# Softmax attention of a fused two-block kernel: scores of two heads issued in alternating row halves of the array, two steps ahead, both branches in one sequence

## The chip, the cores and the metric

The program runs on one core of a Trainium2 chip. Its time is the device time of one execution in microseconds (us); less is better. Three runs of the kernel before gave 1527.52, 1529.42 and 1529.79 us, median 1529.42 us. The profile is of one more execution.

## The reference

The reference computes two transformer-like blocks on one sequence of T = 512 tokens of width 1024, all in float32. The first block (pooling mixer, convolution, feed-forward) isn't touched. The second has an attention called NSA with 8 heads of 64 channels in 2 groups, so 4 heads (q = 0 to 3) share the keys and values of a group (g = 0, 1). It has three branches; the change is in two of them, the "selected" and the "window" branch. With 512 tokens, at most 8 blocks of 64 keys exist while 16 may be selected, and the window is as long as the sequence, so both are plain causal softmax attention over all earlier tokens, each with keys and values of its own:

```python
ss = einsum('bghqd,bgqnld->bghqnl', q_pos, ks)      # scores of the selected branch
p_s = masked_softmax(ss, m_s)                        # causal
o_s = einsum('bghqm,bgqmd->bghqd', p_s, vs)
sw = einsum('bghqd,bgkd->bghqk', q_pos, kwin)        # scores of the window branch
p_w = masked_softmax(sw, m_w)                        # causal
o_w = einsum('bghqk,bgkd->bghqd', p_w, vwin)
return gt[..., 0:1] * o_c + gt[..., 1:2] * o_s + gt[..., 2:3] * o_w
```

Beside it the block needs the gate of the NSA output, tanh of h @ (1024 columns of w_in_2), a full product that doesn't depend on the attention.

## The kernel before

The order of the instructions of each engine is written out by hand. Each engine runs its own list; semaphores order them. Products of the large matrices split every operand in a high and a low part (fp32r) and add three products: high by high, high by low, low by high. A block of 128 output columns is 8 x 3 = 24 matmuls of 128x128 by 128x512 into one of four PSUM banks G[0..3]. Four more banks M[0..3] serve everything else.

The stage of the change stands between the compressed branch (lines 770 to 816) and the product "branch2" (lines 888 to 895). It interleaves two things on TensorE:

- The attention. For each branch i (0, 1), query tile t (0 to 3, 128 queries each) and head q (0 to 3) there is one step, 32 in all, and a step has two halves, g = 0 and g = 1. `scores(step, g)` (lines 835 to 843) adds the causal mask by a bf16 matmul with the identity (L840), the earlier keys (L842, t times 128 columns, none at t = 0) and the diagonal keys (L843, 128 columns) into bank M[g]. Its operands lie in the rows 64g to 64g+63, so a score matmul uses half of the rows of the array. Each such f32 matmul appears in the trace as two matmul records. VectorE takes the row maximum (L1854) and negates it (L1856); ScalarE computes exp (L1304) into PB and the row sum; TensorE transposes the probabilities, t + 1 pieces (L850), into M[2]; VectorE copies them to PT[g] (L1864); TensorE multiplies by the values (L857) into M[3], which gathers all eight heads of a query tile. After four steps VectorE scales by the reciprocal sums (L1871 to L1876) and GpSimd adds the tile to OA (L2066).
- The gate product, 8 blocks = 192 matmuls (L830), cut in portions of two or three between the attention's pieces. ScalarE takes each block away with tanh (`a_out`, L1296) and splits the weights' high part (L959); GpSimd makes the low part (L2064).

The order on TensorE in a step of the kernel before is: transpose (g=0), scores of the next step (g=0), gate portion, transpose (g=1), values (g=0), scores of the next step (g=1), gate portion, values (g=1). The two branches are a Python loop over i; `done` (line 867) spreads 72 of each branch's 96 gate matmuls over its 16 steps, 12 stand ahead and 12 behind. The keys of a branch are copied by ScalarE to `k_now` (L1291, L1311) before its first scores.

`take(b)` makes TensorE wait until the bank M[b] was read for all earlier uses, `misc[b].wait` does the same without a new use, and `evac` does so for G.

Of the kernel before, what the change touches and what calls it, by code (L numbers as in the profile page):

```python
# [24 lines left out]
P = 128  # L25
T = 512
# [89 lines left out]
def build(nc, a, out):  # L116
# [4 lines left out]
    def at(name, shape, dt, kb):  # L121
        return nc.alloc_sbuf_tensor_at(name, [P] + shape, dt, offset=16512 + int(kb * KB))
# [172 lines left out]
    KNOW = at("k_now", [T], f32, R1 + 84)  # L295
# [14 lines left out]
    OUT_BANKS = M[0:3] + [G[(PH["fdown2"][2] + k) % 4] for k in (7, 4, 5, 6)] + M[0:1]  # L310

    read = [S(f"misc_read{i}") for i in range(4)]
    DVE_TILES, ACT_TILES = (0, 2, 4, 6, 7), (1, 3, 5)

    H2, F2 = 7 * KT, 4 * KT
# [106 lines left out]
    def _(pe):  # L422
# [394 lines left out]

        sM, _, mM, _ = PH["merge_a"]

        def gate_matmuls(i, first, count):  # L820

            for x in range(first, first + count):
                bl, kt, n = x // 24, x % 24 // 3, x % 3
                m, s = mM + bl + 4 * i, sM + bl // 2 + 2 * i
                if x % 48 == 0:
                    pe.wait_ge(S("lo_done"), s + 1)
                if x % 24 == 0:
                    pe.wait_ge(evac[m % 4], m // 4 + 1)
                w, y = ((hi_of, HHI), (hi_of, HLO), (lo_of, HHI))[n]
                mm = nc.tensor.matmul(G[m % 4][:], w(s)[:, kt, P * (bl % 2):P * (bl % 2) + P], y[:, kt, :],  # L830
                                      start=x % 24 == 0, stop=x % 24 == 23)
                if x % 24 == 23:
                    mm.then_inc(S("block_full"), 1)

        def scores(step, g):

            t, q = step // 4, step % 4
            bank, w = take(g), t * P
            qs = QT[64 * g:64 * g + 64, q, w:w + P]
            nc.tensor.matmul(bank[:, w:w + P], IDENTB[:], CAUSB[:], start=True, stop=False)  # L840
            if t:
                nc.tensor.matmul(bank[:, 0:w], qs, KNOW[64 * g:64 * g + 64, 0:w], start=False, stop=False)  # L842
            nc.tensor.matmul(bank[:, w:w + P], qs, KNOW[64 * g:64 * g + 64, w:w + P], start=False, stop=True).then_inc(S("scores_full"), 1)  # L843

        def transpose_probs(step, g):
            t, q = step // 4, step % 4
            misc[g].wait(pe)
# [5 lines left out]
        def values(i, step, g):  # L853
            t, q = step // 4, step % 4
# [7 lines left out]
        for i in range(2):  # L862
            pe.wait_ge(S("keys_moved"), i + 1)
            for g in range(2):
                scores(0, g)
            gate_matmuls(i, 0, 12)
            done = [12 + 72 * n // (8 * TT) for n in range(8 * TT + 1)]
            for step in range(4 * TT):
                for g in range(2):
                    transpose_probs(step, g)  # L870
                    if g:
                        if step % 4 == 0:
                            take(3)
                        values(i, step, 0)
                    if step < 4 * TT - 1:
                        scores(step + 1, g)
                    n = 2 * step + g
                    gate_matmuls(i, done[n], done[n + 1] - done[n])
                misc[2].wait(pe)
                values(i, step, 1)  # L880
            gate_matmuls(i, 84, 12)
        pe.wait_ge(S("oa_added"), 2 * TT + 1)
        for k in range(4):
            bank = take(k)
# [3 lines left out]
        s0, _, b0, _ = PH["branch2"]  # L888
        for k in range(4):
            misc[k].wait(pe)  # L890
        for j in range(4):
# [48 lines left out]
    def _(act):  # L940
# [20 lines left out]
        def full(m, i=0, per=0):  # L961
            act.wait_ge(S("block_full"), m + 1 + i * per)
# [323 lines left out]
        gate_out(7)  # L1286

        sM, _, mM, _ = PH["merge_a"]
        act.wait_ge(S("ropes_ready"), 2)
        act.wait_ge(S("windows_a"), 4)  # L1290
        A_(KNOW[:], KR[:, 0, :], ACT.Copy).then_inc(S("keys_moved"), 1)  # L1291
        for i in range(2):
            def a_out(bl):
                m = mM + bl
                full(m, i, 4)
                A_(GT[:, bl + 4 * i, :], G[m % 4][:], ACT.Tanh, scale=0.5).then_inc(evac[m % 4], 1)  # L1296

            for step in range(4 * TT):
                t, q = step // 4, step % 4
                w = (t + 1) * P  # L1300
                for g in range(2):
                    act.wait_ge(S("neg_ready"), 2 * step + g + 1 + 32 * i)
                    act.wait_ge(S("probs_T_full"), 2 * step + 1 + g + 32 * i)
                    A_(PB[q % 2][:, g, 0:w], M[g][:, 0:w], ACT.Exp, bias=NG[q % 2][:, g:g + 1],  # L1304
                       accum_out=SUM[t % 2][:, 4 * g + q:4 * g + q + 1]).then_inc(read[g], 1)
                if q == 0 and t % 2 == 0:
                    split_hi(sM + t // 2 + 1 + 2 * i)
                if q == 2 and t:
                    a_out(t - 1)
            act.wait_ge(S("keys_moved"), 1 + i)  # L1310
            A_(KNOW[:], KR[:, 1, :], ACT.Copy).then_inc(S("keys_moved"), 1)  # L1311
            a_out(3)
# [73 lines left out]
    def _(dve):  # L1386
# [457 lines left out]
        for t in range(TT):  # L1844
# [4 lines left out]
        for i in range(2):  # L1849

            def row_max(s, g):
                q = s % 4
                dve.wait_ge(S("scores_full"), 2 * s + g + 1 + 32 * i)
                step.inc(V.reduce_max(NM[q % 2][:, g:g + 1], M[g][:, 0:(s // 4 + 1) * P], AX.X))  # L1854
                step.wait(dve)
                V.tensor_scalar(NG[q % 2][:, g:g + 1], NM[q % 2][:, g:g + 1], -1.0, None, MUL).then_inc(S("neg_ready"), 1)  # L1856

            row_max(0, 0)
            row_max(0, 1)
            for s in range(4 * TT):  # L1860
                t, w = s // 4, (s // 4 + 1) * P
                for g in range(2):
                    dve.wait_ge(S("probs_T_full"), 4 + 2 * s + g + 1 + 32 * i)
                    V.tensor_copy(PT[g][:, 0:w], M[2][:, 0:w]).then_inc(read[2], 1)  # L1864
                    if s < 4 * TT - 1:
                        row_max(s + 1, g)
                if s % 4 < 3:
                    continue

                dve.wait_ge(S("pv_done"), 8 * (t + 1) + 32 * i)  # L1870
                step.inc(V.reciprocal(FS[:], SUM[t % 2][:]))  # L1871
                step.wait(dve)
                step.inc(V.tensor_tensor(FS[:], FS[:], GATES[:, t, 1 + i:24:3], MUL))
                step.wait(dve)
                dve.wait_ge(S("oa_added"), t + 1 + 4 * i)
                V.tensor_tensor(chunks(OTMP[:], HD), chunks(M[3][:], HD),  # L1876
                                FS[:].unsqueeze(2).broadcast_to([P, HEADS, HD]), MUL).then_inc(read[3], 1)
# [78 lines left out]
    def _(pool):  # L1956
# [101 lines left out]
        for i in range(2):  # L2058
            for t in range(TT):
                if t % 2 == 0:  # L2060
                    s = sM + t // 2 + 1 + 2 * i
                    pool.wait_ge(S("hi_done"), s + 1)
                    pool.wait_ge(S("lo_done"), s)
                    Q.tensor_tensor(lo_of(s)[:], raw_of(s)[:], f(hi_of(s)[:]), SUB).then_inc(S("lo_done"), 1)  # L2064
                pool.wait_ge(read[3], 17 + t + 1 + 4 * i)
# [30 lines left out]
```

## Time and profile before

| | |
|---|---|
| median of three runs | 1529.42 us (1527.52 to 1529.79) |
| profiled execution, its own time | 1527.95 us |
| its span (first to last instruction) | 1525.9 us |
| TensorE matmul busy | 1478.5 us, 97% |
| VectorE, ScalarE, GpSimd busy | 798.5, 510.5, 154.5 us |
| mean granted TensorE clock | 0.982 |
| first score matmul of the stage to first transpose of its result | 896.98 us to 1057.05 us |

Times within the execution are in us from the start of the span. A record of a matmul lasts longer than the array is held by it, since matmuls are pipelined; how long one holds the array is read from the start of one to the start of the next. PE is TensorE's matmuls, PEld its weight loads, DVE is VectorE, ACT ScalarE, POOL GpSimd.

### The profile page before, as it was taken

What the parts mean: (1) busy time and instruction counts of PE and PEld (TensorE: products, weight loads), DVE (VectorE), ACT (ScalarE), POOL (GpSimd) and SP (SyncE); (2) the same over time, 40 slices, a digit from 0 to 9 for tenths busy, and PEclk for the clock granted to TensorE, in tenths of its full rate; (3) what the DMA queues carried; (4) which work ended last, traced back from release to release, by engine and by line L of the source; (5) the groups of instructions that cost most, each with busy time, mean ns of one, the idle gap of its engine ahead of it and who ended that gap; (6) DMA issues with size and microseconds to landing.
All of it is one profiled execution on the core that took longest, in us unless ns stands there. A gap on an engine that the chain in (4) does not pass through costs nothing.

```text
span 1525.9 us, 17210 instructions
## 1 busy us (share of the span) xinstructions
PE 1478.5 (97%) x7202; PEld 1208.5 (79%) x7202; DVE 798.5 (52%) x1057; ACT 510.5 (33%) x688; POOL 154.5 (10%) x114
## 2 busy tenths in 40 slices
PE   5999999899999999899999999999999999999997
PEld 4888688688888888678877778787887888888886
DVE  5999673654233343483964555454545554535433
ACT  5223333543232222354533223332243232212214
POOL 0040013100000000200420211110220000000002
PEclk9999999999999999999999799999999999999999
DMA  5332225013323233312342010000222323232321
GB/s 156 111 111 84 82 83 165 29 60 107 101 93 107 86 109 98 111 57 89 84 120 76 28 56 29 28 29 26 73 95 83 111 84 110 86 108 86 108 83 56
DMA packets 138137, 129.54 MB, mean 85 GB/s; under 512 B 14581, under 2 KB 134636, under 8 KB 138060
## 3 DMA queue, kind: packets, MB, share of 16 engines
q1 hardware_dynamic: 135552, 124.27, 26.1%
q0 software_dynamic: 992, 3.47, 0.7%
q8 instruction: 57, 0.93, 0.3%
q10 hardware_dynamic: 1516, 0.69, 0.2%
q14 instruction: 20, 0.16, 0.0%
HBM read 126.32 MB, written 2.10 MB: 84 GB/s over the span
## 4 chain that ended last, share of the span: by engine, by line
PE 96%; DVE 2%; ACT 1%; DMA 1%; issue 0%; ACTq 0%; DVEq 0%
PE gemm L433 73%; PE gemm L830 4%; PE gemm L534 3%; PE misc L857 2%; PE misc L842 2%; PE misc L850 1%; PE gemm L573 1%; PE misc L843 1%; PE misc L684 1%; PE misc L773 1%; PE gemm L629 1%; DMA conv_rows<-in_conv_w 1%; PE gemm L584 0%; PE misc L489 0%; PE gemm L640 0%
## 5 line engine op out<-in xcount | busy, mean ns | idle before, releaser
L1401 DVE TENSOR_TENSOR w_lo<-w_raw,w_hi 128x2048 fp32r<-128x2048 f32 (+1 forms) x109 | 247.6, 2271 | 183.3 <-ACT w_hi L959 183.3
L433 PE MATMUL gemm<-h_hi,w_hi 128*128 128x512 f32 x864 | 341.3, 395 | 0.0
L433 PE MATMUL gemm<-h_hi,w_lo 128*128 128x512 f32 x864 | 337.7, 391 | 0.0
L433 PE MATMUL gemm<-h_lo,w_hi 128*128 128x512 f32 x864 | 337.7, 391 | 0.0
L959 ACT ACTIVATE w_hi<-w_raw 128x2048 fp32r<-128x2048 f32 (+1 forms) x113 | 213.9, 1892 | 142.8 <-PE gemm L433 139.5
L433 PEld LDWEIGHTS gemm<-h_hi,w_hi 128*128 128x128 f32 x864 | 163.3, 189 | 37.2 <-issue 2.7
L433 PEld LDWEIGHTS gemm<-h_lo,w_hi 128*128 128x128 f32 x864 | 163.3, 189 | 34.3 <-issue 1.0
L433 PEld LDWEIGHTS gemm<-h_hi,w_lo 128*128 128x128 f32 x864 | 163.0, 189 | 34.3
L433 PE MATMUL gemm<-n_hi,w_hi 128*128 128x512 f32 x352 | 137.4, 390 | 1.6 <-DVE n_lo L1891 1.6
L433 PE MATMUL gemm<-n_lo,w_hi 128*128 128x512 f32 x352 | 137.0, 389 | 0.0
L433 PE MATMUL gemm<-n_hi,w_lo 128*128 128x512 f32 x352 | 136.9, 389 | 0.0
L433 PE MATMUL gemm<-f_hi,w_hi 128*128 128x512 f32 x320 | 124.5, 389 | 0.0
L433 PE MATMUL gemm<-f_lo,w_hi 128*128 128x512 f32 x320 | 124.5, 389 | 0.0
L433 PE MATMUL gemm<-f_hi,w_lo 128*128 128x512 f32 x320 | 124.5, 389 | 0.0
L2009 POOL TENSOR_TENSOR sq_sum<-sq_sum,sq 128x512 f32<-128x512 f32 x28 | 39.1, 1397 | 725.2 <-ACT sq L1327 373.8
L1479 DVE SCALAR_TENSOR_TENSOR conv_out<-v_padded,conv_cols,conv_out 128x512 f32<-128x512 f32 x120 | 89.8, 808 | 0.5
L433 PEld LDWEIGHTS gemm<-n_hi,w_hi 128*128 128x128 f32 x352 | 66.1, 188 | 16.1 <-DVE n_lo L1891 2.3
L433 PEld LDWEIGHTS gemm<-n_hi,w_lo 128*128 128x128 f32 x352 | 66.1, 188 | 13.9
L433 PEld LDWEIGHTS gemm<-n_lo,w_hi 128*128 128x128 f32 x352 | 66.1, 188 | 13.5
L433 PEld LDWEIGHTS gemm<-f_hi,w_lo 128*128 128x128 f32 x320 | 60.1, 188 | 12.6
L433 PEld LDWEIGHTS gemm<-f_lo,w_hi 128*128 128x128 f32 x320 | 60.1, 188 | 12.5
L433 PEld LDWEIGHTS gemm<-f_hi,w_hi 128*128 128x128 f32 x320 | 60.1, 188 | 12.3
(393 smaller groups left out, 1882.6 us busy)
## 6 DMA issues: line engine op xcount, KB each, us to landing
w_raw<-in_w_in SPq DMA_DIRECT2D x62, 512.0 KB, 4.6
w_raw<-in_w_down SPq DMA_DIRECT2D x32, 512.0 KB, 4.1
w_raw<-in_w_up SPq DMA_DIRECT2D x28, 512.0 KB, 4.6
w_raw<-in_w_ffn_gate SPq DMA_DIRECT2D x22, 512.0 KB, 4.4
w_raw<-in_w_ffn_up SPq DMA_DIRECT2D x22, 512.0 KB, 4.5
w_raw<-in_w_ffn_down SPq DMA_DIRECT2D x16, 512.0 KB, 4.2
w_raw<-in_w_o SPq DMA_DIRECT2D x8, 512.0 KB, 4.1
w_raw<-in_w_out SPq DMA_DIRECT2D x8, 512.0 KB, 4.1
```

Source lines behind the costliest of these rows:

```text
L433: mm = nc.tensor.matmul(bank[:], w(s)[:, kt, col0:col0 + P], x(n), start=first, stop=last)
L534: mm = nc.tensor.matmul(G[m % 4][:], wide(w(s0 + j))[:, k, P * b:P * b + P], x[:, k, :], start=k == 0 and n == 0, stop=k == 3 and n == 2)
L573: nc.tensor.matmul(G[(m + b) % 4][:], w(s + b // 2)[:, k, P * (b % 2):P * (b % 2) + P], HHI[:, k, :], start=k == 0 and w is hi_of, stop=False)
L629: nc.tensor.matmul(G[m % 4][:], w(s)[:, k, c0:c0 + P], UHI[:, k, :], start=k == 0 and w is hi_of, stop=False)
L684: mm = nc.tensor.matmul(banks[q][:, cs], kl[rows, j, cs], ql[rows, j, cs], start=True, stop=True)
L830: mm = nc.tensor.matmul(G[m % 4][:], w(s)[:, kt, P * (bl % 2):P * (bl % 2) + P], y[:, kt, :], start=x % 24 == 0, stop=x % 24 == 23)
L842: nc.tensor.matmul(bank[:, 0:w], qs, KNOW[64 * g:64 * g + 64, 0:w], start=False, stop=False)
L857: mm = nc.tensor.matmul(M[3][:, hd * HD:(hd + 1) * HD], PT[g][:, kb * P:(kb + 1) * P], VT[:, i, kb, g * 64:g * 64 + 64], start=kb == 0, st ...
L959: nc.scalar.activation(part(hi_of(s), s), part(raw_of(s), s), ACT.Copy).then_inc(S("hi_done"), 1)
L1401: V.tensor_tensor(part(lo_of(s), s), part(raw_of(s), s), f(part(hi_of(s), s)), SUB).then_inc(S("lo_done"), 1)
L1479: ins = V.scalar_tensor_tensor(y, x, w, y, MUL, ADD)
L2009: Q.tensor_tensor(SQA[:], SQA[:], SQ[j % 2][:], ADD).then_inc(S("sq_added"), 1)
```

## The change

The score matmuls of both groups are issued by one call, alternating between the lower and the upper half of the rows. A step's two score banks alternate between M[0:2] and G[2:4], and the gate blocks use G[0] and G[1] alone. The scores of step s+2 are issued in step s (before: s+1). The 32 steps of both branches are one sequence, in which 12 gate matmuls stand ahead, 164 between and 16 behind. The copy of the keys to `k_now` is gone. VectorE negates both row maxima with one instruction; a new semaphore `exp_done` counts exps. The weight splits of the gate product move to the steps after which their blocks end.

TensorE:

```diff
-        def scores(step, g):
-            t, q = step // 4, step % 4
-            bank, w = take(g), t * P
-            qs = QT[64 * g:64 * g + 64, q, w:w + P]
-            nc.tensor.matmul(bank[:, w:w + P], IDENTB[:], CAUSB[:], start=True, stop=False)
-            if t:
-                nc.tensor.matmul(bank[:, 0:w], qs, KNOW[64 * g:64 * g + 64, 0:w], start=False, stop=False)
-            nc.tensor.matmul(bank[:, w:w + P], qs, KNOW[64 * g:64 * g + 64, w:w + P], start=False, stop=True).then_inc(S("scores_full"), 1)
+        def scores(step):
+            i, t, q = step // 16, step % 16 // 4, step % 4
+            banks, w = SCORE[step % 2], t * P
+            if step >= 2:
+                pe.wait_ge(S("exp_done"), 2 * step - 2)
+            for g in range(2):
+                nc.tensor.matmul(banks[g][:, w:w + P], IDENTB[:], CAUSB[:], start=True, stop=False)
+            if t:
+                for g in range(2):
+                    rows = slice(64 * g, 64 * g + 64)
+                    nc.tensor.matmul(banks[g][:, 0:w], QT[rows, q, w:w + P], KR[rows, i, 0:w], start=False, stop=False)
+            for g in range(2):
+                rows = slice(64 * g, 64 * g + 64)
+                nc.tensor.matmul(banks[g][:, w:w + P], QT[rows, q, w:w + P], KR[rows, i, w:w + P],
+                                 start=False, stop=True).then_inc(S("scores_full"), 1)
...
+        misc[0].wait(pe)
+        misc[1].wait(pe)
+        scores(0)
+        for b in range(mM - 4, mM):
+            if b % 4 >= 2:
+                pe.wait_ge(*evac_at(b))
+        scores(1)
+        gate_matmuls(0, GATE_DONE[0])
+        for step in range(STEPS):
+            transpose_probs(step, 0)
+            if step:
+                values(step - 1, 1)
+            gate_matmuls(GATE_DONE[2 * step], GATE_DONE[2 * step + 1])
+            transpose_probs(step, 1)
+            if step + 2 < STEPS:
+                scores(step + 2)
+            gate_matmuls(GATE_DONE[2 * step + 1], GATE_DONE[2 * step + 2])
+            if step % 4 == 0:
+                take(3)
+            values(step, 0)
+        misc[2].wait(pe)
+        values(STEPS - 1, 1)
+        gate_matmuls(GATE_DONE[2 * STEPS], 8 * 24)
```

ScalarE, VectorE and GpSimd:

```diff
+        for step in range(STEPS):
+            for g in range(2):
+                act.wait_ge(S("neg_ready"), step + 1)
+                if step >= 2:
+                    act.wait_ge(S("probs_T_full"), 2 * step + 1 + g)
+                A_(PB[q % 2][:, g, 0:w], SCORE[step % 2][g][:, 0:w], ACT.Exp, bias=NG[q % 2][:, g:g + 1],
+                   accum_out=SUM[t % 2][:, 4 * g + q:4 * g + q + 1]).then_inc(S("exp_done"), 1)
+            if step == 1:
+                split_hi(sM + 1)
+            for bl in range(8):
+                if step == BLOCK_STEP[bl] + 1:
+                    a_out(bl)
+                    if bl % 2:
+                        split_hi(sM + bl // 2 + 2)
...
+        row_max(0)
+        row_max(1)
+        for s in range(STEPS):
+            probs_copy(s, 0)
+            if s and s % 4 == 0:
+                scaled_values(s // 4 - 1)
+            probs_copy(s, 1)
+            if s + 2 < STEPS:
+                row_max(s + 2)
+        scaled_values(STEPS // 4 - 1)
...
+        merge_split_lo(sM + 1)
+        for step in range(STEPS):
+            for bl in (1, 3, 5):
+                if step == BLOCK_STEP[bl] + 1:
+                    merge_split_lo(sM + bl // 2 + 2)
```

## Rows read from the trace of the kernel before

**Rows 1.** The page: busy time by engine, and the chain by line.
```profile
PE 1478.5 (97%) x7202; PEld 1208.5 (79%) x7202; DVE 798.5 (52%) x1057; ACT 510.5 (33%) x688; POOL 154.5 (10%) x114
PE gemm L433 73%; PE gemm L830 4%; PE gemm L534 3%; PE misc L857 2%; PE misc L842 2%; PE misc L850 1%; PE gemm L573 1%; PE misc L843 1%; PE misc L684 1%; PE misc L773 1%; PE gemm L629 1%; DMA conv_rows<-in_conv_w 1%; PE gemm L584 0%; PE misc L489 0%; PE gemm L640 0%
```
**Rows 2.** Windows: busy time by engine over the whole stage.
```profile
core 0: us, PE busy (x) PEld busy (x) DVE busy (x) ACT busy (x) POOL busy (x), PEclk, DMA share, GB/s
896.90:1057.10 160.20, 159.09 (x962) 126.20 (x962) 80.82 (x217) 51.38 (x141) 28.33 (x12) 1.00 0.09 27
```
**Rows 3.** Chain of waits in the stage: start us, us, what.
```profile
984.30 0.42 PE misc L843 x2
984.72 0.66 PE gemm L830 x2
...
990.17 0.42 PE misc L842 x2
990.59 0.22 PE misc L843 x2
...
1006.09 0.63 PE misc L842 x2
...
1041.12 0.84 PE misc L842 x2
1041.95 0.22 PE misc L843 x2
1042.17 0.89 PE gemm L830 x3
1043.07 0.84 PE misc L857 x8
...
1047.46 0.84 PE misc L842 x2
```
**Rows 4.** Timeline, TensorE, 733 to 738: start us, us, what.
```profile
733.66 0.39 PE L433 MATMUL gemm<-h_lo,w_hi 128*128 128x512 f32 x1
733.89 0.39 PE L433 MATMUL gemm<-h_hi,w_lo 128*128 128x512 f32 x1
734.21 2.06 PE L684 MATMUL misc<-q_level_even,k_level_even 64*128 64x128 f32 x32
736.19 0.50 PE L433 MATMUL gemm<-h_hi,w_hi 128*128 128x512 f32 x1
736.53 0.39 PE L433 MATMUL gemm<-h_lo,w_hi 128*128 128x512 f32 x1
```
**Rows 5.** Timeline, idle weight loads at a branch's end and tile starts.
```profile
971.41 0.42 PEld L850 LDWEIGHTS misc<-ident,probs 128*128 128x128 f32 x4 [0.81 <-issue]
915.22 0.20 PEld L850 LDWEIGHTS misc<-ident,probs 128*128 128x128 f32 x2 [0.47 <-issue]
932.24 0.31 PEld L850 LDWEIGHTS misc<-ident,probs 128*128 128x128 f32 x3 [0.29 <-issue]
```
**Rows 6.** Timeline at the start of the stage.
```profile
896.98 0.22 PE L840 MATMUL misc<-causal,ident_b 128*128 128x128 bf16 x1
897.75 0.10 PEld L840 LDWEIGHTS misc<-causal,ident_b 128*128 128x128 bf16 x1 [0.33 <-DVE oa_tokens L1847]
```
**Rows 7.** Timeline: copy at t=0, then maximum, negation and exp at t=3.
```profile
981.14 0.27 PE L850 MATMUL misc<-ident,probs 128*128 128x128 f32 x1
981.45 0.29 DVE L1864 COPY probs_T<-misc 128x128 f32<-128x128 f32 x1 [2.56 <-PE misc L850]
...
1042.21 0.69 DVE L1854 TENSOR_REDUCE row_max<-misc 128x1 f32<-128x512 f32 x1 [1.26 <-PE misc L843]
1042.94 0.15 DVE L1856 TENSOR_SCALAR neg_max<-row_max 128x1 f32<-128x1 f32 x1
1043.12 0.69 ACT L1304 ACTIVATE probs<-misc,neg_max 128x512 f32<-128x512 f32 x1 [2.28 <-DVE neg_max L1856]
```
**Rows 8.** Clock elsewhere (windows), and TensorE's wait behind the stage (timeline).
```profile
733.00:738.00 5.00, 5.00 (x46) 4.10 (x45) 5.00 (x6) 3.15 (x6) 1.91 (x2) 1.00 0.01 3
764.00:770.00 6.00, 5.06 (x47) 4.20 (x47) 6.00 (x7) 3.38 (x6) 1.96 (x3) 1.00 0.17 34
882.00:885.00 3.00, 3.00 (x25) 2.86 (x26) 0.48 (x1) 0.00 (x0) 0.00 (x0) 0.50 0.03 5
1061.21 0.47 PE L433 MATMUL gemm<-oa_hi,w_hi 128*128 128x512 f32 x1 [2.26 <-DVE oa_lo L1880]
1062.00:1066.00 4.00, 4.00 (x12) 3.19 (x11) 2.45 (x2) 0.00 (x0) 0.00 (x0) 0.58 0.18 46
```

More of the change, by code:

```diff
@@ L294, in build @@
     KC = at("k_cmp", [32], f32, R1 + 65.625)
-    KNOW = at("k_now", [T], f32, R1 + 84)
     PC, PCT = at("p_cmp", [TT, HEADS, 32], f32, SB), at("p_cmp_T", [2 * TT, P], f32, SB + 4)
@@ L312, in build @@
     read = [S(f"misc_read{i}") for i in range(4)]
+    STEPS = 8 * TT
+    SCORE = [M[0:2], G[2:4]]
+    GATE_FIRST, GATE_LAST = 12, 16
+    GATE_DONE = [GATE_FIRST + (8 * 24 - GATE_FIRST - GATE_LAST) * n // (2 * STEPS) for n in range(2 * STEPS + 1)]
+    BLOCK_STEP = [next((n // 2 for n in range(2 * STEPS) if GATE_DONE[n + 1] >= 24 * (bl + 1)), STEPS) for bl in range(8)]
     DVE_TILES, ACT_TILES = (0, 2, 4, 6, 7), (1, 3, 5)
@@ L818, in _, with gate_matmuls @@
         sM, _, mM, _ = PH["merge_a"]
-        def gate_matmuls(i, first, count):
-            for x in range(first, first + count):
+        def gate_matmuls(first, last):
+            for x in range(first, last):
                 bl, kt, n = x // 24, x % 24 // 3, x % 3
-                m, s = mM + bl + 4 * i, sM + bl // 2 + 2 * i
+                m, s = mM + bl, sM + bl // 2
                 if x % 48 == 0:
@@ L827, in gate_matmuls @@
                 if x % 24 == 0:
-                    pe.wait_ge(evac[m % 4], m // 4 + 1)
+                    if bl < 2:
+                        for b in range(mM - 4, mM):
+                            if b % 4 == bl:
+                                pe.wait_ge(*evac_at(b))
+                    else:
+                        pe.wait_ge(*evac_at(m - 2))
                 w, y = ((hi_of, HHI), (hi_of, HLO), (lo_of, HHI))[n]
-                mm = nc.tensor.matmul(G[m % 4][:], w(s)[:, kt, P * (bl % 2):P * (bl % 2) + P], y[:, kt, :],
+                mm = nc.tensor.matmul(G[bl % 2][:], w(s)[:, kt, P * (bl % 2):P * (bl % 2) + P], y[:, kt, :],
                                       start=x % 24 == 0, stop=x % 24 == 23)
@@ L833, in gate_matmuls @@
                     mm.then_inc(S("block_full"), 1)
-        def scores(step, g):
-            t, q = step // 4, step % 4
-            bank, w = take(g), t * P
-            qs = QT[64 * g:64 * g + 64, q, w:w + P]
-            nc.tensor.matmul(bank[:, w:w + P], IDENTB[:], CAUSB[:], start=True, stop=False)
-            if t:
-                nc.tensor.matmul(bank[:, 0:w], qs, KNOW[64 * g:64 * g + 64, 0:w], start=False, stop=False)
-            nc.tensor.matmul(bank[:, w:w + P], qs, KNOW[64 * g:64 * g + 64, w:w + P], start=False, stop=True).then_inc(S("scores_full"), 1)
+        def scores(step):
[5 more added lines that the diff above has]
+                nc.tensor.matmul(banks[g][:, w:w + P], IDENTB[:], CAUSB[:], start=True, stop=False)
+            if t:
+                for g in range(2):
[5 more added lines that the diff above has]
+                                 start=False, stop=True).then_inc(S("scores_full"), 1)
         def transpose_probs(step, g):
-            t, q = step // 4, step % 4
-            misc[g].wait(pe)
+            t, q = step % 16 // 4, step % 4
+            pe.wait_ge(S("exp_done"), 2 * step + g + 1)
             bank = take(2)
@@ L851, in transpose_probs, with values @@
             mm.then_inc(S("probs_T_full"), 1)
-        def values(i, step, g):
-            t, q = step // 4, step % 4
+        def values(step, g):
+            i, t, q = step // 16, step % 16 // 4, step % 4
             hd = 4 * g + q
@@ L861, in _ @@
         pe.wait_ge(S("ropes_ready"), 6)
[L862 to L881, printed above, removed]
+        misc[0].wait(pe)
+        misc[1].wait(pe)
+        scores(0)
+        for b in range(mM - 4, mM):
+            if b % 4 >= 2:
+                pe.wait_ge(*evac_at(b))
+        scores(1)
[15 more added lines that the diff above has]
+        gate_matmuls(GATE_DONE[2 * STEPS], 8 * 24)
         pe.wait_ge(S("oa_added"), 2 * TT + 1)
@@ L890, in _ @@
             misc[k].wait(pe)
+        for bl in (6, 7):
+            pe.wait_ge(*evac_at(mM + bl))
         for j in range(4):
@@ L1288, in _, with a_out @@
         sM, _, mM, _ = PH["merge_a"]
[L1289 to L1312, printed above, removed]
+        def a_out(bl):
+            full(mM + bl)
+            A_(GT[:, bl, :], G[bl % 2][:], ACT.Tanh, scale=0.5).then_inc(evac[(mM + bl) % 4], 1)
+        for step in range(STEPS):
+            t, q = step % 16 // 4, step % 4
+            w = (t + 1) * P
+            for g in range(2):
[11 more added lines that the diff above has]
+                        split_hi(sM + bl // 2 + 2)
+        for bl in range(8):
+            if BLOCK_STEP[bl] + 1 >= STEPS:
+                a_out(bl)
         for k in range(4):
@@ L1848, in _ @@
                             FC[:, 8 * t:8 * t + 8].unsqueeze(2).broadcast_to([P, HEADS, HD]), MUL).then_inc(read[b], 1)
[L1849 to L1877, printed above, removed]
@@ new lines, in row_max, with probs_copy @@
+        def row_max(s):
+            w = (s % 16 // 4 + 1) * P
+            for g in range(2):
+                dve.wait_ge(S("scores_full"), 2 * s + g + 1)
+                step.inc(V.reduce_max(NM[s % 2][:, g:g + 1], SCORE[s % 2][g][:, 0:w], AX.X))
+            step.wait(dve)
+            V.tensor_scalar(NG[s % 2][:], NM[s % 2][:], -1.0, None, MUL).then_inc(S("neg_ready"), 1)
+        def probs_copy(s, g):
+            w = (s % 16 // 4 + 1) * P
+            dve.wait_ge(S("probs_T_full"), 4 + 2 * s + g + 1)
+            V.tensor_copy(PT[g][:, 0:w], M[2][:, 0:w]).then_inc(read[2], 1)
@@ new lines, in scaled_values @@
+        def scaled_values(n):
+            i, t = n // TT, n % TT
+            dve.wait_ge(S("pv_done"), 8 * (n + 1))
+            step.inc(V.reciprocal(FS[:], SUM[t % 2][:]))
+            step.wait(dve)
+            step.inc(V.tensor_tensor(FS[:], FS[:], GATES[:, t, 1 + i:24:3], MUL))
+            step.wait(dve)
+            dve.wait_ge(S("oa_added"), n + 1)
+            V.tensor_tensor(chunks(OTMP[:], HD), chunks(M[3][:], HD),
+                            FS[:].unsqueeze(2).broadcast_to([P, HEADS, HD]), MUL).then_inc(read[3], 1)
@@ L2057, in _, with merge_split_lo @@
         sM = PH["merge_a"][0]
[L2058 to L2065, printed above, removed]
+        def merge_split_lo(s):
+            pool.wait_ge(S("hi_done"), s + 1)
+            pool.wait_ge(S("lo_done"), s)
+            Q.tensor_tensor(lo_of(s)[:], raw_of(s)[:], f(hi_of(s)[:]), SUB).then_inc(S("lo_done"), 1)
+        merge_split_lo(sM + 1)
[3 more added lines that the diff above has]
+                    merge_split_lo(sM + bl // 2 + 2)
+            if step % 4 == 3:
+                n = step // 4
+                t = n % TT
+                pool.wait_ge(read[3], 17 + n + 1)
                 Q.tensor_tensor(OA[:, t, :], OA[:, t, :], OTMP[:], ADD).then_inc(S("oa_added"), 1)
```

## The prediction

> **What bounds the kernel now.** I read the page first, then the windows over the stage that the diff touches, then the chain of waits inside it, then single stretches of the timeline. The page shows TensorE 97% busy, and nearly all of the chain is TensorE [rows 1], so time comes off only where TensorE's own work shrinks. The stage reads the same: of the 160.2 us from its first score to the first transpose behind it TensorE is busy 159.1, VectorE 80.8, ScalarE 51.4, GpSimd 28.3, at the full granted clock (1.00 in the window, the 2.4 GHz level) [rows 2]. So I price the stage in time during which the array is held, and then ask whether the new order leaves it waiting.
>
> The chain tells what a score call costs. Its two L842 records take 0.42, 0.63 and 0.84 us at 128, 256 and 384 columns, its L843 records (128 columns) 0.22 us when they come behind L842 and 0.42 us when, at t = 0, they come first [rows 3]. So 128 columns of f32 scores cost 0.21 to 0.22 us, and whichever comes first pays another 0.20 us: the change from the mask matmul, which uses all rows, to half of the rows. Going back costs the same. A gate matmul holds the array 0.23 us (733.66 to 733.89 [rows 4]), two of them 0.45 and three 0.68, but behind a score call the chain shows 0.66 and 0.89 [rows 3]: 0.20 us again. A score call thus costs (t + 1) x 0.215 + 0.40 us beside its mask matmul, and there are 64 calls, 16 for each t.
>
> **The change part by part.**
>
> Switches. The pair of groups goes in and out of the half-row arrangement once for a step instead of twice: 32 round trips fewer at 0.40 us, 12.8 us. Bounds: 0 if the array drained between the two groups, and 12.8. The stretch at 734 shows no drain inside 32 alternating records, so I take 12.8.
>
> Columns. All score calls together have 16 x (1 + 2 + 3 + 4) = 160 units of 128 columns, 160 x 0.215 = 34.4 us. What do they cost when the halves alternate? L684 does this already: 32 records, which are 16 matmuls of 64 rows by 128 columns, alternating between lower and upper rows and between two banks. The gate-like matmul ahead starts at 733.89 and holds the array to 734.12; the second one behind starts at 736.53, so the first one computed from about 736.30 on. Between lie 2.18 us [rows 4]; less 0.40 for the two switches they are 1.78 us, 0.111 a matmul against 0.215 alone. Two heads side by side cost barely more than one. Bounds for 160 units: 0 (no overlap) and 17.2 us (half of all). By the L684 row it is 160 x 0.104 = 16.6; part of the 0.111 is a fixed cost of a record that a 384-column one pays once, so I take 17.0 us.
>
> At this place a rule of the Trainium skill speaks against me. "TensorE: Matmul & The Clock Gate", section "What overlaps and what doesn't" in Part 3, says that matmuls start and end strictly in program order. Then the second record of group 0 would hold up group 1, and the pair would take more than one group's time; what that would give is the second rival below. "TensorEngine Tiling (Array Packing)", sections Theoretical Speedup and Key Properties, states up to twice the speed at 64 rows and a drain at a change of mode; with that the trace agrees, by 0.111 against 0.215 us and by the 0.20 us of a switch.
>
> Mask, transposes, values, gate matmuls: same counts (64, 160 records, 320 records, 192). Their neighbours are permuted, but each step has as many places as before where a short matmul precedes a load that it can't hide. I take 0; the bounds are 32 x 0.06 = 2 us either way (one load of 0.11 less the 0.05 of a short matmul beside it, once a step).
>
> Stalls that go. Before, the last step of a branch has no scores to put between its transposes, and the copy of PT holds TensorE up: the weight loads idle 0.81 us [rows 5], in which the last gate matmul still runs 0.23, so some 0.58 us, twice. Where a tile begins, VectorE's scaling sits ahead of a copy: idle loads of 0.47 and 0.29 us, 0.24 and 0.06 net, twice each [rows 5]. Sum 1.76 us. In the new order values(step - 1, 1), 16 x 0.06 to 0.84 us, and the gate portion lie between the two transposes in every step, and the scaling has a whole step to finish, so I count all of it gained, 1.8 us; bounds 0 and 1.8.
>
> The start. Before, the first score call ran at 896.98, inside a time in which TensorE then waited for VectorE to read M[1] (idle 0.33 us to 897.75) [rows 6]. Now scores(0) waits for both banks and starts at 897.75, so a call that was hidden is exposed: 0.4 us lost (bounds 0 and 0.8).
>
> Key copies on ScalarE (two) are off the path, as ScalarE is a third busy; 0, and at most the 0.6 us each that a copy takes.
>
> New waits. TensorE's order now is T(s,0), V(s-1,1), gates, T(s,1), S(s+2), gates, V(s,0), with T transposes, V values, S scores. (a) T(s,1) waits for the copy of T(s,0). At t = 0 the transpose starts at 981.14 and the copy ends 0.60 us later [rows 7]; with some 0.14 us for the release that is 0.74. TensorE has 0.11 (transpose) + 0.22 (values) + 2 x 0.23 = 0.79 us to do. At t = 3 it is 0.44 + 0.2 + 0.69 + 0.14 = 1.47 against 0.44 + 0.84 + 0.45 = 1.73. It fits, by 0.05 us at t = 0, if VectorE is free. (b) VectorE is in row_max(s+1) ahead of that copy: from the end of the scores two maxima and a negation, at t = 3 2 x 0.69 + 0.15 + gaps [rows 7] = 1.7 us, while TensorE has 0.20 + 0.58 + 0.84 + 0.44 + 0.2 = 2.3 us until the copy can start. At t = 0 it is 0.9 against 1.3. (c) exp: the negation now needs both heads. From the scores' end to the second exp's end at t = 3 1.7 + 2 x 0.8 = 3.3 us, while T(s,0) comes a step and a half later; a step at t = 3 takes 6.3 us before (1041.12 to 1047.46 [rows 3]) and some 5.1 after. At t = 0 some 2 us against 3. Only a weight split on ScalarE (1.9 us, with a tanh 2.5) in the t = 0 steps of the second branch can eat that. (d) A gate block waits for the tanh of the block two before, whole steps earlier; the weight parts come 8 steps ahead of use. (e) The end: VectorE's and GpSimd's last work on the tile takes 2.8 us, 16 gate matmuls hold TensorE 3.6 us; no wait, as before. I put 0.6 us for (a) to (c) together; bounds 0 and 10 (the third rival).
>
> Sum against the profiled execution: -12.8 - 17.0 - 1.8 + 0.4 + 0.6 = -30.6 us, so 1527.95 - 30.6 = 1497.4 there (span 1495.3). The median of the runs is 1.47 us above the profiled execution, so 1498.8 us is the forecast for the median. The stage goes from 160 to 129.5 us.
>
> Behind the stage TensorE waits 2.26 us for VectorE, and then the clock falls: 0.58 over the next 4 us [rows 8], worth 1.7 us. With everything 30 us earlier this fall may go or come at another wait; the new wait of some 1.2 us at the start is between one of 0.94 us without a fall (inside 764 to 770, clock 1.00 [rows 8]) and this one. So 1.7 us either way, twice at most.
>
> **The rivals.**
>
> 1. Overlap shared out worse for wide matmuls: the row at 734 has 128 columns and start=True; here they are up to 384 wide and add to a bank. With no overlap at all for L842 (its 96 of 160 units), 96 x 0.107 = 10.3 us are lost: 1509 us. For it: no wide pair is in the trace. Against it: nothing in the row depends on width.
>
> 2. Strict order of starts (the rule above), as a mechanism here: each f32 matmul is two records, a and b; a0, b0, a1, b1 run with only b0 beside a1, and b1 beside the next a0. In units of one 128-column record the pair takes 3, 5, 8 and 11 at t = 0 to 3 against 4, 8, 12 and 16 before: 13 records of 0.108 us saved, 8 times, 11.2 instead of 17.0 us, so 1504.6 us. Against it: in a long alternation both orders give nearly 0.11 a matmul, and the 1.78 us are nearer to 16 than to 17 record times, but one record is all that separates them.
>
> 3. The softmax becomes the bound: VectorE, serving copy, maxima and copy in strict order, gets to each first copy one maximum late, 0.29 to 0.69 us, less the slack of (a). Some 0.3 us in each of 32 steps is 10 us: 1509 us. For it: the slack of 0.05 us at t = 0. Against it: VectorE has 80.8 us of work for 129.5 us.
>
> 4. The other side: the clock. The granted clock was 0.50 at 882 to 885 while TensorE was 100% busy with 64-row matmuls [rows 8]. If the paired scores let it fall through the stage, every us of array time counts twice; the saving is used up once 30.6 us of the 129.5 run at 1.2 GHz, and with half of the stage at that level the time is 1498.8 + 65 = 1564 us. Slower from a quarter of the stage on. Against it: those matmuls are 31 columns wide, while the 128-column pairs at 734 ran at clock 1.00 [rows 8], and here gate matmuls of full size stand between all pairs.
>
> 5. The change doesn't do what it says: the two heads don't run at the same time and only switches and stalls go: 1498.8 + 17.0 = 1515.8 us. Rows 4 exclude it nearly.
>
> **How the numbers follow.** The forecast 0.68 (its own range 1495 to 1503: 2 us for the neighbours, 1.7 for the clock, 1 for stalls); strict order 0.12; wide matmuls overlap worse 0.05; softmax late 0.09; no overlap 0.03; clock 0.02; something else 0.01. Eight in ten need the forecast's range and most of the cases up to 1509: 1494 to 1509. A measurement of this kernel tells 0.2%, 3 us, from no change. All cases but the clock and the unknown lie at least 13 us below: faster 0.97, same 0.01, slower 0.02.
>
> **What would show it.** Right: in the stage each score pair takes (t + 1) x 0.22 + 0.40 us in the chain, with two records starting within some 0.01 us of each other; a t = 3 step of 5.1 us; 129 to 131 us from first score to first transpose of OA; no idle time ahead of the transposes (L850). Wrong: score pairs of 3, 5, 8, 11 records (rival 2), DVE copies as what ended TensorE's idle time (rival 3), a granted clock under 0.95 in the stage (rival 4), or a change of more than 2 us elsewhere in the span.

## The result and the profile after

The changed kernel takes 1512.12 us in the median of four runs (1511.92 to 1514.10), the kernel before 1528.47 us in its four; the ratio is 0.9901, 95% interval 0.9878 to 0.9924. It is faster by some 16 us, where 30.6 us were forecast, and 1512 us lies above the range of 1494 to 1509 us. Ratios are taken over executions in the usual state; all are, except for two of the five of e3 below.

The page of the profile after (an execution of 1514.1 us, span 1512.0) still shows TensorE busy nearly throughout, but one new name stands in the chain:

```profile
PE 1455.8 (96%) x7202; PEld 1195.8 (79%) x7202; DVE 802.8 (53%) x1025; ACT 506.4 (33%) x685; POOL 153.8 (10%) x114
PE 94%; DVE 3%; ACT 1%; DMA 1%; issue 0%; ACTq 0%; DVEq 0%
PE gemm L437 74%; PE gemm L839 3%; PE gemm L538 3%; PE misc L873 2%; PE misc L866 1%; PE gemm L577 1%; PE misc L688 1%; PE gemm L633 1%; PE misc L777 1%; DMA conv_rows<-in_conv_w 1%; DVE neg_max L1876 1%; PE misc L855 1%; PE gemm L855 1%; PE gemm L588 0%; PE misc L493 0%
```

A negation of two numbers per row is 1% of the span. The window over the stage answers to [rows 2]:

```profile
core 0: us, PE busy (x) PEld busy (x) DVE busy (x) ACT busy (x) POOL busy (x), PEclk, DMA share, GB/s
899.40:1043.30 143.90, 135.60 (x961) 113.10 (x962) 84.42 (x184) 47.14 (x139) 28.28 (x12) 0.96 0.09 30
```

The stage (first mask matmul to first transpose of OA) fell from 160.1 to 143.8 us; 129.5 were forecast. TensorE is idle for 8.3 us of it and its mean clock is 0.96. Measured in this way the stage leaves out a wait that is new: TensorE now stands idle for 0.88 us ahead of its first mask matmul, at the wait for both banks. The gain at this place is thus some 15.4 us, and these two executions show none elsewhere: behind the stage both take 468.8 us, and the one after is already 1.6 us later at the first L688 (L684 before), long ahead of the change. Where nothing disturbs it, a step is as forecast. The chain at t = 3 (start us, us, what) answers to [rows 3]:

```profile
1023.35 0.85 PE misc L855 x4
1024.20 0.22 PE misc L858 x4
1024.42 0.66 PE gemm L839 x2
...
1028.49 0.85 PE gemm L855 x4
```

Four records, two heads, take the 0.85 us that two records of one head took; a step takes 1028.49 - 1023.35 = 5.14 us (6.34 before, 5.1 forecast).

Nearly all of the missing time is in four places. The first, as a timeline (start us, us, engine, line, what, idle before):

```profile
904.27 4.53 POOL L2091 TENSOR_TENSOR w_lo<-w_raw,w_hi 128x2048 fp32r<-128x2048 f32 x1 [44.27 <-ACT w_hi L980]
905.16 0.49 DVE L1874 TENSOR_REDUCE row_max<-misc 128x1 f32<-128x128 f32 x2 [0.24 <-PE misc L858]
905.68 3.14 DVE L1876 TENSOR_SCALAR neg_max<-row_max 128x2 f32<-128x2 f32 x1
908.74 0.28 DVE L1882 COPY probs_T<-misc 128x128 f32<-128x128 f32 x1
909.16 0.30 PE L866 MATMUL misc<-ident,probs 128*128 128x128 f32 x1 [2.16 <-DVE probs_T L1882]
```

GpSimd's weight split runs from 904.27 to 908.80. The negation begins 1.4 us into it and ends at 908.82, 0.02 us behind it. The copy that TensorE needs is queued behind the negation, and TensorE stands idle for 2.16 us. The maximum ahead of it, which reads PSUM, and copies out of PSUM during the split took their usual 0.25 to 0.29 us. The same happens at the other three splits (two of them shown):

```profile
935.35 4.52 POOL L2091 TENSOR_TENSOR w_lo<-w_raw,w_hi 128x2048 fp32r<-128x2048 f32 x1
935.71 4.18 DVE L1876 TENSOR_SCALAR neg_max<-row_max 128x2 f32<-128x2 f32 x1
...
1012.63 4.54 POOL L2091 TENSOR_TENSOR w_lo<-w_raw,w_hi 128x2048 fp32r<-128x2048 f32 x1 [6.67 <-ACT w_hi L980]
1015.29 1.90 DVE L1876 TENSOR_SCALAR neg_max<-row_max 128x2 f32<-128x2 f32 x1
```

A fifth negation waited for another GpSimd instruction, the addition to OA:

```profile
975.56 1.29 POOL L2102 TENSOR_TENSOR oa_tokens<-oa_tokens,o_scaled 128x512 f32<-128x512 f32 x1 [17.95 <-DVE o_scaled L1893]
976.10 0.77 DVE L1876 TENSOR_SCALAR neg_max<-row_max 128x2 f32<-128x2 f32 x1
```

It too ends 0.03 us behind it, but so short a wait costs TensorE nothing that the trace shows. The others do: the idle times ahead of L866 are 2.16, 2.89, 2.32 and 0.89 us, 8.3 together. Behind each of the first three the granted clock falls to the 1.2 GHz level for 3.4 us. In windows, behind the first and between that and the second:

```profile
910.80:914.30 3.50, 3.50 (x20) 2.72 (x19) 0.66 (x3) 1.37 (x5) 0.00 (x0) 0.51 0.77 264
914.30:935.00 20.70, 20.70 (x157) 17.32 (x158) 13.20 (x37) 8.87 (x26) 2.16 (x2) 1.00 0.00 1
```

Each such fall costs half of its length, 1.7 us, so 5.1 us. Idle and clock make 13.4 us of the 14.3 that the stage is above the forecast (15.2 with the wait ahead of it).

### The profile page after: what moved, and what is told of

The parts are those of the page before. It is cut to its first block, busy times and chain, and to the rows that moved or that the text cites. A ratio compares the mean times of both kernels' runs of the same rounds, so it can differ in the third digit from the quotient of the medians.

```text
span 1512.0 us, 17171 instructions
## 1 busy us (share of the span) xinstructions
PE 1455.8 (96%) x7202; PEld 1195.8 (79%) x7202; DVE 802.8 (53%) x1025; ACT 506.4 (33%) x685; POOL 153.8 (10%) x114
## 4 chain that ended last, share of the span: by engine, by line
PE 94%; DVE 3%; ACT 1%; DMA 1%; issue 0%; ACTq 0%; DVEq 0%
PE gemm L437 74%; PE gemm L839 3%; PE gemm L538 3%; PE misc L873 2%; PE misc L866 1%; PE gemm L577 1%; PE misc L688 1%; PE gemm L633 1%; PE misc L777 1%; DMA conv_rows<-in_conv_w 1%; DVE neg_max L1876 1%; PE misc L855 1%; PE gemm L855 1%; PE gemm L588 0%; PE misc L493 0%
## 5 line engine op out<-in xcount | busy, mean ns | idle before, releaser
L437 PEld LDWEIGHTS gemm<-n_lo,w_hi 128*128 128x128 f32 x352 | 66.1, 188 | 13.5
```

What stands on the lines that cost most here:

```text
L437: mm = nc.tensor.matmul(bank[:], w(s)[:, kt, col0:col0 + P], x(n), start=first, stop=last)
```

## The experiments

**One-column negations (e1).** This takes away the suspected cause and little else: VectorE has one instruction more in a step, and the exp of group 0 may start one negation sooner.

```diff
-            V.tensor_scalar(NG[s % 2][:], NM[s % 2][:], -1.0, None, MUL).then_inc(S("neg_ready"), 1)
+            for g in range(2):
+                V.tensor_scalar(NG[s % 2][:, g:g + 1], NM[s % 2][:, g:g + 1], -1.0, None, MUL).then_inc(S("neg_ready"), 1)
...
-                act.wait_ge(S("neg_ready"), step + 1)
+                act.wait_ge(S("neg_ready"), 2 * step + g + 1)
```

> The changed kernel with the negation of the row maxima as two instructions of 128x1, as before the change, instead of one of 128x2. Theory (shared way to the memory): a two-column negation is held up while GpSimd runs its 4.5 us weight split, a one-column one is not. Then all negations take 0.15 to 0.2 us, TensorE's idle times of 2.16, 2.89, 2.32 and 0.89 us ahead of transposes go, and with them the three falls of the clock inside the stage (1.7 us each): the stage takes 130 to 131 us instead of 143.8, the time is 1498.7 us (1496 to 1501), ratio to the kernel before 0.980. Rival A (any VectorE instruction at that place waits for GpSimd, or the moved splits themselves do it): 4 to 8 one-column negations still last over 1 us and the time stays near 1512. Rival B (the clock falls because half-row matmuls count as little work): the idle times go but the falls stay, some 1504 us.

Measured: 1498.57 us median (1492.46 to 1500.13), against 1527.08 of the kernel before in the same series, ratio 0.9807 (0.9783 to 0.9832). The instructions of the negation and of the split in e1, by their lines (duration ns min/median/max):

```profile
L1877 DVE TENSOR_SCALAR neg_max<-row_max x64: 142/149/155, 894.4 to 1011.0; 128x1 f32<-128x1 f32 x64
L2092 POOL TENSOR_TENSOR w_lo<-w_raw,w_hi x4: 4547/4553/4562, 898.0 to 993.8; 128x2048 fp32r<-128x2048 f32 x4
```

No negation lasts over 0.155 us though the splits are as long as before, and one pair runs inside a split:

```profile
898.02 4.56 POOL L2092 TENSOR_TENSOR w_lo<-w_raw,w_hi 128x2048 fp32r<-128x2048 f32 x1 [39.44 <-ACT w_hi L980]
899.46 0.21 DVE L1877 TENSOR_SCALAR neg_max<-row_max 128x1 f32<-128x1 f32 x2
```

Over the traces of all kernels here, 72 one-column negations began well inside a weight split or an addition to OA (0.1 us behind its start, 0.3 ahead of its end, or further in), and none lasted over 0.16 us; 32 of two columns did, and each lasted at least 0.35 us. The window over the stage:

```profile
893.10:1023.40 130.30, 130.19 (x961) 109.64 (x962) 73.89 (x216) 46.97 (x139) 28.40 (x12) 1.00 0.11 37
```

The stage takes 130.1 us at clock 1.00. The expectation's rivals A and B fall. One instruction more in each step makes the kernel 13.5 us faster. That its 1498.57 us are the forecast's 1498.8 is in part luck: against the kernel before in the same series it gains 28.5 us, where 30.6 were forecast from a median of 1529.42. (The profiled execution of e1, 1492.46 us, spent 34 us at the lower clock ahead of the stage, where those of the kernel before and of the changed one spent 48, and none behind it; so stages are compared here, not spans.)

**Short splits, two-column negation kept (e2).** This varies the other partner.

```diff
-            Q.tensor_tensor(lo_of(s)[:], raw_of(s)[:], f(hi_of(s)[:]), SUB).then_inc(S("lo_done"), 1)
+            for k in range(KT):
+                ins = Q.tensor_tensor(lo_of(s)[:, k, :], raw_of(s)[:, k, :], f(hi_of(s)[:, k, :]), SUB)
+            ins.then_inc(S("lo_done"), 1)
```

> The changed kernel with its two-column negation kept, but each of GpSimd's four weight splits issued as 8 instructions of 128x256 instead of one of 128x2048. Theory: a negation waits for the GpSimd instruction that is running, so none lasts over 0.6 to 0.8 us (an eighth of 4.5 us and a little), where it was 1.9 to 4.2; up to two or three negations are touched in a split. Time 1500 to 1504 us. Rival A (it waits for the whole burst, or for something else than the instruction): negations of 2 to 4 us as before, near 1512 us.

Measured: 1498.87 us, ratio 0.9814 (0.9798 to 0.9829).

```profile
L1876 DVE TENSOR_SCALAR neg_max<-row_max x32: 168/169/769, 901.0 to 1017.7; 128x2 f32<-128x2 f32 x32
L2092 POOL TENSOR_TENSOR w_lo<-w_raw,w_hi x32: 723/731/746, 904.6 to 1005.3; 128x256 fp32r<-128x256 f32 x32
```

Each split is still a burst of eight, 5.8 us long, but no negation beside one lasts over 0.71 us, less than one GpSimd instruction (0.73 us): the wait is for the instruction that is running, not for the burst. The longest, 0.77 us, runs beside the addition to OA, which is as long as before:

```profile
967.29 1.29 POOL L2104 TENSOR_TENSOR oa_tokens<-oa_tokens,o_scaled 128x512 f32<-128x512 f32 x1 [17.95 <-DVE o_scaled L1893]
967.84 0.77 DVE L1876 TENSOR_SCALAR neg_max<-row_max 128x2 f32<-128x2 f32 x1
```

Waits of that size fit into the slack of a step: the stage takes 130.3 us, and the time lies just below the 1500 to 1504 us expected.

**The old kernel with two-column negations (e3).** The same cause without the change.

```diff
-                V.tensor_scalar(NG[q % 2][:, g:g + 1], NM[q % 2][:, g:g + 1], -1.0, None, MUL)
+                V.tensor_scalar(NG[q % 2][:, 2 * g:2 * g + 2], NM[q % 2][:, 2 * g:2 * g + 2], -1.0, None, MUL)
```

(Maxima and negatives got four columns, set to zero once; the maximum goes to and exp reads column 2g.)

> The kernel before the change with nothing but the shape of its 64 negations changed: row maxima and their negatives lie in four columns, and each negation takes two columns (128x2), of which one is used. Theory: each of the four weight splits on GpSimd now holds up a negation by 1 to 4 us, and as scores are only one step ahead TensorE waits for nearly all of it, with a fall of the clock behind some of them: 12 to 20 us slower, 1541 to 1549 us. Rival A (the place of the splits in the new order is what hurts, not the shape): no change, 1529 us.

Measured: 1618.56 us in the median of five (three at 1617.75 to 1618.56, two at 1642.25 and 1643.59), ratio 1.0596 (1.0572 to 1.0619): 91 us slower, where 12 to 20 were expected. The sign was right and the size wrong by far. The negations do wait (3.52, 4.06, 3.58 and 4.05 us at the four splits), but TensorE is idle only 2.05 and 2.12 us behind two of them. The rest is clock (windows of its profiled execution, which is the one of 1642.25 us):

```profile
903.00:907.00 4.00, 2.47 (x12) 1.55 (x12) 3.79 (x3) 0.00 (x0) 4.00 (x1) 1.00 0.00 0
907.00:912.00 5.00, 4.48 (x15) 3.23 (x16) 2.07 (x9) 1.37 (x6) 0.25 (x1) 0.51 0.65 210
912.00:950.00 38.00, 38.00 (x131) 29.31 (x131) 12.17 (x38) 6.52 (x24) 1.27 (x1) 0.50 0.00 1
950.00:1029.00 79.00, 79.00 (x266) 61.71 (x265) 26.61 (x51) 14.84 (x36) 6.99 (x3) 0.50 0.04 14
1029.00:1047.00 18.00, 15.63 (x82) 11.95 (x81) 8.84 (x18) 4.26 (x11) 5.83 (x2) 0.97 0.03 9
```

After one idle time of 2 us TensorE worked for over 120 us, busy 100% by its records, at the 1.2 GHz level, and then once more, for 119 us, after the second. In the changed kernel it was back after 3.4 us. The executions of 1618 us left no trace, only a mean granted clock of 0.924. An estimate from it, 2 x 0.076 x 1616 us, gives 246 us at the lower level, where the traced kernel before spent 54: so they too lost some 190 us of low clock to the stalls, a little less than the 242 of the trace.

What did TensorE do before its clock rose? Both times the rise comes some 4 us behind the last score call of a branch. The last scores (1025.55) and the first gate matmul that is short again (1030.01) of the first branch:

```profile
1025.55 0.63 PE L843 MATMUL misc<-k_now,q_rope 64*128 64x128 f32 x2
...
1028.73 1.06 PE L850 MATMUL misc<-ident,probs 128*128 128x128 f32 x4
1029.44 0.74 PE L830 MATMUL gemm<-h_lo,w_hi 128*128 128x512 f32 x1
1030.01 0.40 PE L830 MATMUL gemm<-h_hi,w_lo 128*128 128x512 f32 x1
```

In the second branch the last scores stand at 1162.11 and the short matmul at 1166.56.

**e3 with short splits (e8).** If the stall is what sets it off, short splits must cure all of it.

> As e3_before_wide_neg (the kernel before with two-column negations), but GpSimd's four weight splits are issued as 8 short instructions each. Theory: the 90 us of e3 are one stall of 2 us on TensorE per branch and a clock that stays at 0.50 for some 120 us behind it, so with no wait over 0.8 us the clock stays at 1.00 and the time is 1527 to 1531 us. Rival (the two-column form itself, or its late use by ScalarE, costs): 1540 us or more.

Measured: 1527.41 us, ratio 0.9999 (0.9989 to 1.0008). No negation over 0.67 us (and that one beside an addition to OA), no low clock between 889 and 1062. The two-column form costs nothing in itself; 91 us hang on whether one GpSimd instruction is 4.5 or 0.73 us long.

**Pairing undone (e7).** Scores become calls of one group again; look-ahead, banks and single sequence stay.

```diff
+            if step + 2 < STEPS:
+                scores(step + 2, 0)
             gate_matmuls(GATE_DONE[2 * step], GATE_DONE[2 * step + 1])
             transpose_probs(step, 1)
             if step + 2 < STEPS:
-                scores(step + 2)
+                scores(step + 2, 1)
```

> As e1_narrow_neg, but each group's mask and score matmuls are a call of their own again: group 0's behind the first transpose and values, group 1's behind the second transpose. Two steps ahead, banks, gate portions and one sequence are kept. Theory: this undoes just the pairing, 12.8 us of switches and 17.0 us of columns: stage 160 us less 1.8 of stalls, time e1 + 29.8 = 1528 us. Rival (the look-ahead and the single sequence carry part of the gain): e1 + 15 to 25 us.

Measured: 1524.67 us, ratio 0.9978 (0.9966 to 0.9990); e1 + 26.1 us. Its stage, with TensorE never waiting inside it:

```profile
898.60:1056.70 158.10, 158.03 (x961) 126.86 (x962) 73.54 (x216) 47.09 (x139) 28.33 (x12) 1.00 0.09 28
```

Measured between the same two instructions it is 157.9 us against 130.1 in e1: pairing is worth 27.8 us (29.8 forecast). All the rest of the change, with one-column negations, is worth 160.1 - 157.9 = 2.2 us, less than the 0.2% that tells a kernel from another safely, though the interval here is clear of 1. Of these 2.2 the wait of 0.88 us ahead of the stage, which e7 has too, must be taken off: some 1.3 us are left.

**Order within a pair (e4).** All of group 0's score matmuls, then all of group 1's.

> As e1_narrow_neg, but after the two mask matmuls all score matmuls of group 0 are issued, and then all of group 1, not in turn. Compared with e1. Theory 1 (starts in program order, as the 0.11 us a matmul of the alternating stretch may hide): little overlaps but the last record, 15 to 17 us slower than e1, some 1515 us. Theory 2 (the queue looks ahead, and each half of the rows runs its own stream): the same time as e1 within 2 us.

Measured: 1497.63 us, ratio 0.9804 (0.9782 to 0.9826), stage 130.2 us (e1 130.1). The timeline of a pair at t = 3 in e4:

```profile
1004.07 0.92 PE L855 MATMUL misc<-k_rope,q_rope 64*128 64x384 f32 x4
1004.82 0.40 PE L856 MATMUL misc<-k_rope,q_rope 64*128 64x128 f32 x4
1005.15 0.50 PE L839 MATMUL gemm<-h_hi,w_lo 128*128 128x512 f32 x1
```

Although group 0 has four records ahead of group 1's first in the program, both heads are done in 1.08 us (1004.07 to 1005.15), as when alternating (1.07). The first records of the two heads start 0.013 us apart, and group 1's starts ahead of the last three of group 0, which stand in front of it in the program. So matmuls of different halves of the rows don't start in strict program order here, against the rule that the prediction quotes. Alternating isn't what brings the gain; standing side by side without an all-row matmul between is.

**One step ahead (e6).** Pairs kept, scores of s+1 in step s.

> As e1_narrow_neg, but scores are issued one step ahead (step s issues s+1), pairs and all else kept. Theory: from the end of a pair to its first transpose TensorE has 1.0 us of work at t=0 and 1.6 at t=3, while maxima, negation and first exp need 1.3 and 2.5 us; so 0.3 to 1 us of waiting in each of 32 steps, 10 to 30 us over e1, 1508 to 1528 us, and more if the clock falls behind the waits. Rival (the second step ahead is not needed once heads are paired, since the copies wait less): within 2 us of e1.

Measured: 1522.09 us, ratio 0.9966 (0.9952 to 0.9980), e1 + 23.5 us, inside the expected 10 to 30. Who waited for whom in its stage (us in total, times, longest):

```profile
PE misc L866 <- ACT probs L1320: 17.3, 30, 0.9
```

Between 0.19 and 0.88 us ahead of nearly each first transpose. So paired scores need the second step ahead: with one, most of what pairing gives goes back into waiting for exp.

**Other banks first (e5).** Step 0 uses G[2:4], step 1 M[0:2].

> As e1_narrow_neg, but step 0 puts its scores in G[2:4], which are free early, and step 1 in M[0:2], which VectorE still reads. Theory: TensorE's first score no longer waits for VectorE's last reads of M; the wait of 0.8 us behind L819 shrinks to 0.2 to 0.4, the stage ends some 0.5 us earlier relative to its last L819. In the time that is 0.03%, too little to see in the runs: 1498 us, same as e1. Rival: the second score call waits for M[1] instead, and nothing is gained even in the trace.

Measured: 1499.29 us, ratio 0.9814 (0.9800 to 0.9828). In the trace the wait for VectorE ahead of the masks shrinks from 0.88 to 0.34 us, and from the end of L819 to the first gate matmul 1.5 us pass instead of 2.1. The times can't tell it from e1.

**Unpaired with two-column negations (e9).** Which part brings the clock back?

> As e7_unpaired (two steps ahead, one sequence, no pairs), but with the two-column negation of the changed kernel. In e3 the clock stayed at 0.50 for some 120 us behind one stall, in the changed kernel for 3.4 us. Theory 1 (unpaired half-row scores are what keeps the clock from coming back): stalls of 1 to 3 us as in the changed kernel and then stretches of tens of us at 0.50: over 1560 us. Theory 2 (the old order of portions, one step ahead, is what kept it low): falls of 3.4 to 7 us, 1524.7 + 13 = 1535 to 1545 us.

Measured: 1548.57 us, ratio 1.0136 (1.0119 to 1.0153), e7 + 23.9 us; neither theory's number. TensorE is idle 0.91, 0.90 and 1.08 us at three splits; behind the first two the clock stays up, behind the third it is low for 41 us:

```profile
986.00:990.00 4.00, 2.92 (x19) 2.09 (x18) 3.52 (x4) 0.81 (x4) 2.91 (x1) 1.00 0.00 1
990.00:1031.00 41.00, 41.00 (x141) 32.04 (x139) 10.95 (x31) 7.15 (x25) 1.28 (x1) 0.51 0.08 26
1031.50:1077.00 45.50, 45.50 (x284) 37.34 (x283) 21.45 (x43) 11.15 (x27) 8.38 (x4) 1.00 0.07 24
```

Two unpaired kernels stayed low for 41 to 123 us, the paired one for 3.4 us three times. Together with the rises behind the last scores in e3 this speaks for the unpaired scores as the work in which the clock doesn't come back. But in e9 it came back at 1031.4 amid such scores; that the order of the portions adds to it in e3 isn't excluded, and what exactly decides was not isolated.

Nor does the length of a stall alone decide whether the clock falls. Behind the stage TensorE waits for VectorE in every kernel (1061.21 in [rows 8]), for 2.20 to 2.26 us; in the traces of before, the changed kernel, e5, e6, e8 and e9 a fall of 3.4 us follows, in those of e1, e2, e3, e4 and e7 none.

| kernel | pairs | negation | GpSimd split | median us | stage us |
|---|---|---|---|---|---|
| before | no | 128x1 | 4.5 us | 1528.47 | 160.1 |
| changed | yes | 128x2 | 4.5 us | 1512.12 | 143.8 |
| e1 | yes | 128x1 | 4.5 us | 1498.57 | 130.1 |
| e2 | yes | 128x2 | 8 x 0.73 us | 1498.87 | 130.3 |
| e3 | no | 128x2 | 4.5 us | 1618.56 | 274.5 (in 1642.25) |
| e8 | no | 128x2 | 8 x 0.73 us | 1527.41 | 160.3 |
| e7 | no, two ahead | 128x1 | 4.5 us | 1524.67 | 157.9 |
| e9 | no, two ahead | 128x2 | 4.5 us | 1548.57 | 179.9 |

## Why the prediction was wrong, point by point

- What bounds the kernel: right. TensorE's array time in the stage; the gain came from there alone.
- Switches 12.8 and columns 17.0 us: right within 2 us. 27.8 of 29.8 us by e7 against e1 (the two terms were not measured apart), the chain's 0.85 us for both heads at 384 columns, 5.14 us a step at t = 3. Rivals 1, 2 and 5 (wide matmuls, strict order, no overlap) are out, rival 2 by e4 above all.
- Stalls of the old order 1.8, start 0.4 and new waits 0.6 us: together a gain of 0.8 us, measured some 1.3 with one-column negations. At the start TensorE waits 0.88 us for bank M[1]; before, the first score call filled nearly all of that time (TensorE was idle for 0.14 us of 897 to 899), so more than the 0.4 was lost there and a little more gained elsewhere.
- New waits: this is the step that failed. Points (b) and (c) took "two maxima and a negation", at the durations of [rows 7], and the sum gave (a) to (c) together 0.6 us with a bound of 10. The negation's row there is one of 128x1; the change makes it 128x2, which has no row in the trace before. I priced an instruction of a new shape by its old one, and with 0.15 us it seemed too small to bound from both sides. Its term was 8.3 us of idle TensorE and 5.1 us of clock behind it, 13.4 us together, more than the bound of 10. Point (d) looked at GpSimd's split only as something that is ready in time, never as something VectorE could wait for.
- Rival 3 had the right place (copies queued behind late work of VectorE) and the wrong mechanism: not 0.3 us in each step but a negation of 1.9 to 4.2 us in four of 32.
- Rival 4: the clock did fall inside the stage, but behind the stalls, and with one-column negations it stayed at 1.00 for 130 us of paired scores. In the unpaired order a low clock did stay low for tens of us (e3, e9); that its half-row scores are why is argued above and not shown.
- The range was closed at 1509 by cases that were each priced from the rows, while the failing one had no row.

What the two-column negation waits for is in the Trainium skill, and the prediction didn't use it: "SBUF — State Buffer", section "Who interferes with whom", says that VectorE in its two-port mode and GpSimd take the same pair of ports under an exclusive lock, for the whole instruction, the later one fully blocked; "VectorE: DVE Perf Modes", section "Mode 2×_2P", that a one-source operation from SBUF to SBUF, as tensor_scalar, enters it when its outermost dimension longer than one is even (or odd and equal in source and destination). The traces agree in each point that they can show: the four long negations of the changed kernel end 0.02 us behind GpSimd's instruction, with one column the waits go, with shorter GpSimd instructions they shrink to 0.71 us beside a split, and reads of PSUM beside it aren't touched. That it is this port was not measured apart from that; the effect of shape and partner was.

## What to carry to other kernels

Batching two tiny instructions into one can change what they contend with: look at what else runs beside a VectorE instruction whose sources and destination both lie in SBUF, and give each changed shape a bound of one instruction of its possible partner (here 4.5 us), however small it looks. Issue matmuls that use half of the rows side by side for both halves, in any order, with the results looked at two steps later; and read a stall of 2 us together with what the clock does behind it, since in one kernel that was 3.4 us and in another, in the execution traced, over 120.

## What the runs showed of the hardware that was not expected

- One idle time of 2.05 us on TensorE was followed by some 123 us at the 1.2 GHz level while its records show it 100% busy (e3); 1.08 us by 41 us (e9); 2.16 to 2.89 us by 3.4 us each in the changed kernel; 0.91 us by none (e9), and 2.2 us behind the stage by none in e1.
- TensorE runs the matmuls of one half of the rows beside those of the other even where four records of the first half stand ahead in the program (e4): 1.08 us for both heads against 1.07 when alternating.
- A VectorE instruction on two numbers per row took 4.18 us because of what GpSimd did.
